# Value weights in halves behind the first rows, and last output tiles held in PSUM, in an encoder layer on 8 cores

## The edit

At the start, the value weights are loaded in two halves, each with its own semaphore, without a wait for row tile 0; SyncE issues the loads of row tiles 2 and later after the first half has landed. ScalarE runs one tiny activation before its first real one.

At the end, the `y` products of tiles 13, 14 and 15 are made behind the last round, are not added to the rows by VectorE, and stay in their PSUM banks, where `y_last` accumulates onto them; one addition then takes the sum. Tiles 13 to 15 get three output buffers of their own. The squares of tiles 10 and 11 go from VectorE to ScalarE, and their final scaling from VectorE to ScalarE and GpSimd. Tile 15 is closed and stored in two column halves. The final norm of tile 14 is scheduled into tile 15's closing steps.

```diff
+HELD = (13, 14, 15)
...
+    def turn_in(self, b, kind, key):
+
         self.bank[kind, key] = b
         self.bank_free[kind, key] = self.emptied_by[b]
         self.emptied_by[b] = (EMPTIED[kind], key)
...
         p.turn_of("y", (t, half))
+        if t in HELD:
+            p.emptied_by[p.bank["y", (t, half)]] = None
+            return
         p.add("x1", (t, half))
         if half and t < 12:
             p.later(0, ("sq3", t), ("eps3", t), ("rstd3", t))
             p.later(1, ("x1n", t), ("x1_t", t), lambda: p.later(2, lambda: ended.add(("x1_t", t))))
 
     def y_last(t, half):
-        p.turn_of("y_last", (t, half))
+        if t in HELD:
+            p.turn_in(p.bank["y", (t, half)], "y_last", (t, half))
+        elif half:
+            p.turn_in(p.bank["o_t", LAST], "y_last", (t, half))
+        else:
+            p.turn_of("y_last", (t, half))
         p.add("x1_last", (t, half))
...
+        if t == 15:
+            p.add("end_x2", (t, half))
+            if not half:
+                p.later(1, ("end_sq4", (t, half)))
+            else:
+                for step in (("end_sq4", (t, half)), ("out", 14), ("store", 14), ("end_eps4", t), ("rstd4", t), ("end_out", (t, 0)), ("end_store", (t, 0)), ("end_out", (t, 1)),
+                             ("end_store", (t, 1))):
+                    p.add(*step)
+        elif half:
             p.later(0, ("x2", t))
-            p.later(0 if t < 12 else 1, ("sq4" if t < 12 else "sq4_last", t), ("eps4", t), ("rstd4", t))
-            if t < 8:
-                p.later(0, ("load_x2", t + 4))
-            p.later(1 if t < 12 else 5, ("out", t), ("store", t))
+            if t < 10:
+                p.later(0, ("sq4", t), ("eps4", t), ("rstd4", t))
+                if t < 8:
+                    p.later(0, ("load_x2", t + 4))
+                p.later(1, ("out", t), ("store", t))
+            else:
+                p.later(1, ("sq4_last", t), ("eps4", t), ("rstd4", t))
+                if t < 12:
+                    p.later(5, ("out_scale", t), ("out_gain", t), ("store", t))
+                elif t < 14:
+                    p.later(5, ("out", t), ("store", t))
...
-        mixed = ("mixed",) + tuple(UNITS.index((h, t // 4)) for h in range(NH) if (h, t // 4) != UNITS[-1])
+        mixed = ("mixed",) + ("rounds",) * (t in HELD) + tuple(UNITS.index((h, t // 4)) for h in range(NH) if (h, t // 4) != UNITS[-1])
...
+    ended.add("rounds")
...
+        ze, za = Carver(ZONE[:], zone_b), Carver(ZONE[:], zone_b, oacc_at)
+        self.GP += [ze.take([128, D], F32) for _ in range(2)] + [za.take([128, D], F32)]
...
+def out_buf(t):
+
+    return t % NGP if t < 13 else t - 10
...
+                pe.wait_ge(ld.v_first, 16)
...
-                ins = mixed_rows(bank, t, half, c, c == chunks[0], c == chunks[-1])
+                ins = mixed_rows(bank, t, half, c, c == chunks[0], c == chunks[-1] and t not in HELD)
             ins.then_inc(sem[kind], 1)
 
         elif kind == "y_last":
             t, half = key
             pe.wait_ge(*done("mix_a", len(UNITS) - 1))
-            mixed_rows(bank, t, half, UNITS[-1][0], True, True).then_inc(sem["y_last"], 1)
+            mixed_rows(bank, t, half, UNITS[-1][0], t not in HELD, True).then_inc(sem["y_last"], 1)
...
+            if t not in HELD:
+                dve.wait_ge(*done("x1", key))
+            elif half == 0:
+                dve.wait_ge(*ld.rows2(t))
             dve.tensor_tensor(out=dst, in0=m.bank[p.bank["y_last", key]], in1=dst, op=ALU.add).then_inc(sem["x1_last"], 1)
...
+        elif kind == "end_x2":
+            t, half = key
+            dst = m.GP[out_buf(t)][:, half * 512:(half + 1) * 512]
+            dve.wait_ge(*done("gated", key))
+            dve.scalar_tensor_tensor(out=dst, in0=dst, scalar=0.5, in1=m.X[out_slot(t)][:, half * 512:(half + 1) * 512], op0=ALU.mult,
+                                     op1=ALU.add).then_inc(sem["end_x2"], 1)
+
+        elif kind == "end_out":
+            t, half = key
+            dst = m.GP[out_buf(t)][:, half * 512:(half + 1) * 512]
+            dve.wait_ge(*done("rstd4", t))
+            dve.scalar_tensor_tensor(out=dst, in0=dst, scalar=m.r4[:, t:t + 1], in1=m.GFIN[:, half * 512:(half + 1) * 512], op0=ALU.mult,
+                                     op1=ALU.mult).then_inc(sem["end_out"], 1)
...
+    act.wait_ge(*done("pool_consts", 0))
+    act.activation(out=m.lamt[:, 7:8], in_=m.mhalf[:], func=AF.Square)
...
+        elif kind == "out_scale":
+            t = key
+            act.wait_ge(*done("rstd4", t))
+            act.activation(out=m.GP[out_buf(t)], in_=m.GP[out_buf(t)], func=AF.Copy,
+                           scale=m.r4[:, t:t + 1]).then_inc(sem["out_scale"], 1)
+
+        elif kind == "end_sq4":
+            t, half = key
+            act.wait_ge(*done("end_x2", key))
+            act.activation(out=m.X[out_slot(t)].bitcast(BF16)[:, half * 512:(half + 1) * 512],
+                           in_=m.GP[out_buf(t)][:, half * 512:(half + 1) * 512], func=AF.Square, scale=1.0 / 32.0,
+                           accum_out=m.ss4_end[:, half:half + 1]).then_inc(sem["end_sq4"], 1)
...
-            if t >= NGP:
+            if NGP <= t < 13:
                 act.wait_ge(*ld.out(t - NGP))
...
+        if block == "v":
+            pool.dma_start(out=m.WB[0][:, 0:4, :].rearrange("p c n -> p (c n)"),
+                           in_=m.win_d[WBLOCK["v"]][:, 0:2048]).then_inc(ld.v_first, 16)
+            pool.dma_start(out=m.WB[0][:, 4:8, :].rearrange("p c n -> p (c n)"),
+                           in_=m.win_d[WBLOCK["v"]][:, 2048:4096]).then_inc(ld.w[0], 16)
+            return
...
-            elif key == "v":
-                pool.wait_ge(*ld.rows(0))
...
+        elif kind == "end_eps4":
+            t = key
+            pool.wait_ge(*done("end_sq4", (t, 1)))
+            pool.tensor_scalar(out=m.v4[:, t:t + 1], in0=m.ss4_end[:, 0:1], scalar1=m.ss4_end[:, 1:2], scalar2=EPS, op0=ALU.add,
+                               op1=ALU.add).then_inc(sem["end_eps4"], 1)
+
+        elif kind == "out_gain":
+            t = key
+            pool.wait_ge(*done("out_scale", t))
+            pool.tensor_tensor(out=m.GP[out_buf(t)], in0=m.GP[out_buf(t)], in1=m.GFIN, op=ALU.mult).then_inc(sem["out_gain"], 1)
...
+            if k == 2:
+                sp.wait_ge(ld.v_first, 16)
...
-            sp.wait_ge(*done("out", t))
-            sp.dma_start(out=m.y_d[t * 128:(t + 1) * 128, :], in_=m.GP[t % NGP]).then_inc(ld.stored[t % NGP], 16)
-
-    for t in range(16 - NGP, 16):
-        sp.wait_ge(*ld.out(t))
+            sp.wait_ge(*done("out_gain" if t in (10, 11) else "out", t))
+            sp.dma_start(out=m.y_d[t * 128:(t + 1) * 128, :], in_=m.GP[out_buf(t)]).then_inc(ld.stored[t % NGP], 16)
+
+        elif kind == "end_store":
+            t, half = key
+            cols = slice(half * 512, (half + 1) * 512)
+            sp.wait_ge(*done("end_out", key))
+            sp.dma_start(out=m.y_d[t * 128:(t + 1) * 128, cols], in_=m.GP[out_buf(t)][:, cols]).then_inc(ld.stored[t % NGP], 16)
+
+    sp.wait_ge(*ld.out(13))
+    sp.wait_ge(*ld.out(14))
+    sp.wait_ge(ld.stored[0], 16 * 7)
```

More of the change, by code:

```diff
@@ L102 @@
 UNIT_END = {UNITS[g["unit"]]: g["end"] for g in GROUPS if g["final"]}
+HELD = (13, 14, 15)
 EMPTIED = {"norm": "norm_max", "max_all": "neg_max", "v": "va", "kq": "kq_out", "gate": "gate_raw", "halo": "halo_raw", "c": "c_raw",
            "h": "u", "g": "g_raw", "b": "gb", "o_t": "mix_a", "y": "x1", "y_last": "x1_last", "pg": "tanh_pg", "pp": "gated"}
+TRANSFERS = ("load_x", "load_gmix", "load_w", "load_consts", "x_t", "load_x2", "load_pt", "load_wout", "load_gains", "load_wg", "x1_t",
+             "store", "end_store")
 LENGTH = {"xn": 1.3, "merge": 1.3, "recip": 0.2, "o_ss": 0.7, "conv_0": 0.5, "conv_1": 0.8, "conv_2": 0.8, "mix_c": 0.7, "x1n": 1.3,
@@ L146, in turn_of @@
         b = self.ring[self.turn]
+        self.bank[kind, key] = b
+        self.bank_free[kind, key] = self.emptied_by[b]
+        self.emptied_by[b] = (EMPTIED[kind], key)
+        self.add(kind, key)
+    def turn_in(self, b, kind, key):
         self.bank[kind, key] = b
@@ L411, in pp @@
         p.add("gated", (t, half))
-        if half:
-            p.later(0, ("x2", t))
-            p.later(0 if t < 12 else 1, ("sq4" if t < 12 else "sq4_last", t), ("eps4", t), ("rstd4", t))
-            if t < 8:
-                p.later(0, ("load_x2", t + 4))
-            p.later(1 if t < 12 else 5, ("out", t), ("store", t))
+        if t == 15:
[7 more added lines that the diff above has]
+        elif half:
+            p.later(0, ("x2", t))
+            if t < 10:
[9 more added lines that the diff above has]
+                    p.later(5, ("out", t), ("store", t))
     def close_last(u):
@@ L613, in __init__ @@
             self.at[kind, key] = count[kind]
-        for kind in count:
+        for kind in (k for k in count if k not in TRANSFERS):
             self.sem[kind] = es.enter_context(nc.semaphore("done_" + kind))
@@ L719, in __init__ @@
```

(38 more changed lines are left out.)

## What the kernel has to compute

```python
h = rmsnorm(x, mix_norm_g)                     # x: (4, 4096, 1024) f32
z = h @ w_in                                   # 1024 -> 4096 columns: q, k, v, gate_attn, B, C, h_conv, gate_conv
# head group A: 4 heads of differential attention, bias -slope*|t-s|
probs = softmax(q1 k1^T * scale + bias) - lam * softmax(q2 k2^T * scale + bias)
o_attn = rmsnorm(probs @ v, subln_g) * (1 - lambda_init) * silu(gate_attn)
# head group B: depthwise convolution of width 3
o_conv = B * conv3(C * h_conv) * silu(gate_conv)
x = x + concat([o_attn, o_conv]) @ w_out
x = x + sigmoid(rmsnorm(x, ple_norm_g) @ w_ple_gate) * (p @ w_ple_proj)
return rmsnorm(x, final_norm_g)
```

## Baseline

| | |
|---|---|
| median of 3 runs | 864.43 us (860.99 to 912.56) |
| profiled execution, time | 862.29 us |
| profiled execution, span of the slowest core (core 6) | 861.3 us |
| spans of the eight cores | 855.3 to 861.3 us |
| granted TensorE clock, by core | 0.980 to 0.991 |
| busy share TensorE, ScalarE, VectorE, GpSimd | 90%, 60%, 52%, 28% |

### Profiler output for the unedited kernel

The page is one execution under the profiler, slowest core; times in us unless marked ns, Lnnn a source line. Parts: engine busy times, 40 slices in busy tenths (PEclk is TensorE's granted clock), DMA queues, the critical chain, the costliest instruction groups (busy, mean ns, idle before and its releaser), DMA issues.

```text
span 861.3 us, 18039 instructions; the slowest of 8 cores (855.3 to 861.3 us)
## 1 busy us (share of the span) xinstructions
PE 773.6 (90%) x6216; PEld 420.7 (49%) x6216; DVE 445.7 (52%) x728; ACT 520.8 (60%) x629; POOL 241.4 (28%) x336
## 2 busy tenths in 40 slices
PE   1999989999999899999989997998989999989893
PEld 0544435575555455555544554554545545544341
DVE  3853434521337554456468566245544455435777
ACT  3344348876557577577455566876767677766133
POOL 2566542222000332220234453031401322050021
PEclk9999999999999899999999999999999999999998
DMA  9950345312600200220000272401211122141032
GB/s 226 276 165 1 80 130 137 81 43 37 117 20 2 50 2 1 99 50 2 1 2 1 51 123 68 93 15 62 63 68 44 25 81 81 62 124 38 25 74 122
DMA packets 46839, 58.97 MB, mean 68 GB/s; under 512 B 35488, under 2 KB 35616, under 8 KB 45472
## 3 DMA queue, kind: packets, MB, share of 16 engines
q1 hardware_dynamic: 43872, 43.66, 17.1%
q0 software_dynamic: 2880, 14.16, 9.4%
HBM read 55.19 MB, written 8.39 MB: 74 GB/s over the span
## 4 chain that ended last, share of the span: by engine, by line
PE 64%; DVE 13%; issue 9%; DMA 5%; POOL 4%; ACT 4%; DVEq 0%; ACTq 0%; POOLq 0%; SPq 0%
PE psR L854 22%; PE psA L990 15%; PE psS L961 9%; PE psS L854 5%; PE psR L859 4%; PE psR L1048 3%; ACT ZONE L1467 2%; DMA SGA<-x 2%; DVE ZONE L1213 2%; DMA WB<-w_in 2%; DVE HT L1385 1%; DVE HT L1391 1%; PE psR L1058 1%; PE psS L957 1%; POOL r L1634 1%
## 5 line engine op out<-in xcount | busy, mean ns | idle before, releaser
L1467 ACT ACTIVATE ZONE<-psS,bias 128x1024 bf16<-128x1024 f32 (+3 forms) x340 | 326.9, 1007 | 135.3 <-PE psS L961 111.7
L990 PE MATMUL psA<-VA,ZONE 128*128 128x129 bf16 x3034 | 221.2, 222 | 10.2 <-DVE ZONE L1224 4.5
L990 PEld LDWEIGHTS psA<-VA,ZONE 128*128 128x128 bf16 x3034 | 193.3, 99 | 68.3 <-issue 24.7
L961 PE MATMUL psS<-QT,KT 64*128 64x512 bf16 (+3 forms) x858 | 134.1, 361 | 9.3 <-ACT ZONE L1467 7.0
L854 PE MATMUL psR<-HT,WB 128*128 128x512 bf16 x536 | 128.0, 382 | 3.8 <-DVE SGA L1288 3.0
L854 PEld LDWEIGHTS psR<-HT,WB 128*128 128x128 bf16 x536 | 47.6, 98 | 74.0 <-issue 26.8
L1467 ACT ACTIVATE ZONE<-psS,bias_own 128x1024 bf16<-128x1024 f32 (+3 forms) x69 | 65.6, 999 | 21.8 <-PE psS L961 15.7
L961 PEld LDWEIGHTS psS<-QT,KT 64*128 64x128 bf16 x858 | 33.3, 94 | 60.9 <-issue 39.7
L1627 POOL TENSOR_SCALAR v<-ss 128x1 f32<-128x1 f32 x32 | 7.1, 222 | 194.3 <-DVE QT L1367 79.7
L1565 POOL TENSOR_SCALAR c<-rs,neglam 128x4 f32<-128x4 f32 x15 | 6.7, 449 | 190.0 <-DVE rs L1241 190.0
L1559 POOL TENSOR_TENSOR MIXC<-KT 128x512 bf16<-128x512 bf16 x32 | 35.2, 1102 | 55.5 <-ACT KT L1436 55.3
(11 more groups left out here) (204 smaller groups left out, 1040.3 us busy)
## 6 DMA issues: line engine op xcount, KB each, us to landing
ZONE<-x SPq DMA_DIRECT2D x24, 512.0 KB, 5.1
y<-HT SPq DMA_DIRECT2D x16, 512.0 KB, 2.6
WB<-w_in POOLq DMA_DIRECT2D x6, 1024.0 KB, 10.5
SGA<-x SPq DMA_DIRECT2D x8, 512.0 KB, 16.4
KT<-x SPq DMA_DIRECT2D x8, 512.0 KB, 4.2
VA<-x SPq DMA_DIRECT2D x8, 512.0 KB, 5.3
HT<-w_g POOLq DMA_DIRECT2D x1, 2048.0 KB, 14.3
ZONE<-w_in POOLq DMA_DIRECT2D x1, 1024.0 KB, 9.7
```

Of the source, the lines that this page charges most:

```text
L961: ins = pe.matmul(m.psS[b][:, j * 512 + s0 * 128:j * 512 + s1 * 128], lhsT=m.KT[64 * j:64 * j + 64, h, kt * 128:(kt + 1) * 128], rhs=m.QT[ ...
L990: ins = pe.matmul(m.psA[bk][:, col * 129:col * 129 + 129], lhsT=m.ET[e][:, j * 512 + sb * 128:j * 512 + (sb + 1) * 128], rhs=m.VA[:, t["h" ...
L1467: act.activation(out=dst.rearrange("p (j q) -> p j q", j=2)[:, :, s0:s1], in_=scores, func=AF.Exp, bias=bias, scale=1.0).then_inc(sem["exp ...
```

## Forecast, written ahead of the run

Attention keeps TensorE busy in the middle and stays as it is, so only both ends change: 2.5 us at the start plus 9 at the end, 11.5 us, from 864.4 to 853 us, range 846 to 859.

## On the chip

The edit saved 0.66% of the run time.

| | before | after |
|---|---|---|
| median of 5 runs | 861.23 us | 856.46 us (855.60 to 857.18) |
| spans of the cores in the profiled run | 855.3 to 861.3 us | 849.0 to 856.1 us |
| granted TensorE clock, by core | 0.980 to 0.991 | 0.983 to 0.990 |

The ratio is 0.9934 with a 95% interval of 0.991 to 0.9958, so the change makes the kernel faster by 0.66%, or 5.7 us of 861. (The median of before given ahead of the prediction, 864.43 us, came from three runs.) One of the five runs before took 912.56 us, in a slower state of the chip; the ratio compares fast runs alone.

A forecast was written before the change was run, and what follows sets the result against it.

The forecast's parts named there:

- The start: Before attention: first value product at 14 to 15 us, up to 6 sooner, mostly given back waiting for key weights; 2.5 us gain.
- The last products sooner: Kernel end: without VectorE's four additions (2.48 us in all), TensorE's last mixed products start about 2.5 us sooner.
- The output tiles: Behind the last products: fewer store waits and less VectorE work bring the last gating product from 852.86 to 846, 7 us.
- the ways to the other side: Accumulations held in six banks and ScalarE's work ahead of tanh stall the end; row traffic delays key weights 3 us: 867 us.
- The closing in halves: After the last gating product: squares, scaling and store of the last tile in halves save about 2 us more.

## Looking back

### Why the prediction was right in direction and range and about double in size

Forecast were 11.5 us less, 853 us with a range of 846 to 859. Measured were 5.7 us less by the ratio (0.9934, interval 0.991 to 0.9958), and a median of 856.46 us. The gain is half of the forecast. That 853 came as near as 3.5 us is in part luck: the forecast started from 864.4 us, 3.2 us above the median of the five runs before.

**The main cause.** The whole gain, within the noise, comes from the steps behind the last attention round. From the last score product (the product of queries and keys) to the end of the span, the eight cores took 60.9 us before and 55.6 us after, 5.3 us less. With the start alone put back, the kernel kept the same ratio (0.9935) and the same 55.6 us. Of the 5.3 us, 2.8 come from two parts that pay only together: output buffers of their own for the last three tiles, and the squares and scaling of tiles 10 and 11 moved off VectorE. With both parts put back the stretch took 58.4 us; with the buffers kept and the work back on VectorE 58.4; with the work moved and three buffers in turn 58.9. The other 2.5 us are what is left by subtraction for the tiles held in PSUM, the closing of tile 15 in halves and the new place of tile 14's final norm. Of these only the holding was undone by a run, and that cost 0.5 us. The stretch behind the last gating product (VectorE's product with the gate), where the halves act, shrank by 1.15.

**The start: given back in full, but mostly not where it was said (2.5 us forecast, none found).** It was said that the first value product would come at 14 to 15 us, and that most of this head start would be given back as a wait ahead of the first key product, since the DMA engines are full and the same bytes must pass. The first value product came at 16.6 us, 3.9 us sooner on the mean of the cores, the first key product 0.5 us later (40.6 against 40.1), and the last score product at 796.5 against 796.3. In the code the first value product waits for both halves of its weights. On core 6 they landed at 12.3 and 15.8 us and it begins at 16.01; on six of the eight cores it begins 0.24 us behind the second half. The head start then shrank before any wait for the key weights. On the mean it was 3.9 us at the first value tile, 2.1 at the second and 0.5 at the eighth; the last 1.0 us went in front of the keys. Core 6 shows the same, before (the second and the eighth value tile on TensorE, and GpSimd's issue of the load of the key weights):

```profile
24.27 1.89 PE L854 MATMUL psS<-WB,HT 128*128 128x512 bf16 x8
24.41 0.60 POOL L1497 DMA_DIRECT2D WB<-w_in  x1
...
37.49 1.89 PE L854 MATMUL psS<-WB,HT 128*128 128x512 bf16 x8
```

and after:

```profile
16.01 3.34 PE L900 MATMUL psR<-WB,HT 128*128 128x512 bf16 x8 [1.49 <-DMA WB<-w_in]
17.19 1.06 ACT L1482 ACTIVATE ZONE<-ZONE 128x1024 bf16<-128x1024 f32 x1 [6.26 <-DMA ZONE<-x]
...
21.09 0.61 PE L922 MATMUL psA<-ident_b,ZONE 128*128 128x128 bf16 x8 [1.74 <-DVE ZONE L1127]
21.59 1.89 PE L900 MATMUL psS<-WB,HT 128*128 128x512 bf16 x8
...
25.80 0.61 POOL L1582 DMA_DIRECT2D WB<-w_in  x1
...
36.35 1.89 PE L900 MATMUL psS<-WB,HT 128*128 128x512 bf16 x8
...
39.56 3.61 PE L900 MATMUL psS<-HT,WB 128*128 128x512 bf16 x15 [0.88 <-DMA WB<-w_in]
```

ScalarE waits 6.26 us for the rows of the third tile, whose load was held back, before it can square them, and so the transposition on TensorE waits 1.74 us for VectorE's third normalized tile. From there on a value tile takes 2.4 us against 2.2 before. In the windows of core 6 (us; busy PE, PEld, DVE, ACT, POOL; clock, DMA share, GB/s) VectorE is busy without a gap from 25 us on, as it was before, and TensorE now has gaps; the DMA engines are at 1.0 throughout:

```profile
15.00:20.00 5.00, 3.34 (x8) 1.02 (x8) 0.44 (x1) 2.30 (x4) 0.74 (x2) 1.00 1.00 327
20.00:25.00 5.00, 3.38 (x26) 1.97 (x28) 4.68 (x6) 3.46 (x7) 3.63 (x6) 1.00 1.01 353
25.00:30.00 5.00, 4.88 (x34) 2.58 (x33) 5.00 (x7) 3.00 (x5) 4.41 (x7) 1.00 1.01 318
30.00:40.00 10.00, 8.89 (x63) 4.78 (x63) 10.00 (x14) 2.22 (x5) 5.14 (x14) 1.00 1.02 219
```

The key weights could not profit from the head start, as their load was issued no sooner: at 24.7 us before and 26.1 after, on the mean of the cores, because it stands in GpSimd's order behind the last step for the sixth row tile. It landed at 39.1 and 40.4 us. After the change, the first key product begins 0.24 us behind that landing on seven of the eight cores; before, on two. In none of the kernels run here was this load issued ahead of 24.2 us.

Holding the rows only trades one load for another. With the hold alone removed, the values began at 20.4 us and the keys at 41.0; with the whole start put back, at 21.1 and 41.1. The Trainium skill says, in "DMA: Bandwidth & Descriptors", section "Issuing engines are not separate DMA queues", that loads started by different engines run on the same 16 DMA engines and interleave. The runs agree: with the row loads of SyncE held back, the value weights issued by GpSimd had landed whole at 16.2 us on the mean, and without the hold at 20.1. Whether the key weights would land sooner if they were issued sooner, or the full DMA engines would take that back too, was not separated: issuing them sooner was not tried.

**The last products sooner: mechanism right, size about right (2.5 us forecast, 1.9 found), but it is not worth its length.** It was said that VectorE's four additions stand ahead of its closing product for the last attention unit, and so ahead of TensorE's last products of the output projection. They no longer do: from the last score product to the first of those last products it took 14.89 us before and 13.00 after. With the holding undone 14.89 us came back, but the rest of the end made up for most of it, and the whole stretch grew only from 55.60 to 56.14 us. So in the changed kernel TensorE's start is not what sets the pace behind it. That this time adds up fully is a step that failed.

**The output tiles: the step that failed most (7 us with the 2.5 in it forecast, 4.2 found).** It was said that the last gating product would come 7 us sooner, 2.5 of it by the sooner last products, so the prediction put 4.5 us on the end of the waits for stores and the relief of VectorE together. Counted from the last score product, the last gating product came at 52.4 us before and 48.3 after, and with both of these parts put back at 51.0: they are worth 2.7 us there. The two are not separate gains: in the chain in which ScalarE and VectorE wait for each other, one alone paid nothing, and both together shortened the whole stretch by 2.8 us. What is left of that chain after both are removed was not counted in the sum; it stands only among the ways to the other side, as ScalarE's new work ahead of its tanh steps. On core 6, VectorE's longest waits behind the last products are these (us in total, times, longest):

```profile
DVE HT L1435 <- ACT HT L1562: 3.0, 3, 1.2
DVE ZONE L1435 <- ACT ZONE L1562: 2.7, 1, 2.7
```

L1562 is ScalarE's tanh. It stands in ScalarE's order behind squares, which wait for VectorE's sums, and behind the new scaling of tile 11. The timeline shows the longest of these waits from its origin:

```profile
830.31 1.23 DVE L1441 SCALAR_TENSOR_TENSOR HT<-HT,KT 128x1024 f32<-128x1024 f32 x1
830.33 1.61 POOL L1728 TENSOR_TENSOR r<-v,mhalf 128x1 f32<-128x1 f32 x1
...
832.04 1.15 ACT L1545 ACTIVATE HT<-HT,r 128x1024 f32<-128x1024 f32 x1 [2.13 <-POOL r L1728]
833.09 1.04 ACT L1539 ACTIVATE KT<-HT 128x1024 bf16<-128x1024 f32 x1
...
834.13 0.57 ACT L1562 ACTIVATE ZONE<-psA 128x512 f32<-128x512 f32 x1
...
834.81 0.69 DVE L1435 SCALAR_TENSOR_TENSOR ZONE<-ZONE,psR 128x512 f32<-128x512 f32 x1 [2.68 <-ACT ZONE L1562]
```

A small power step of GpSimd (L1728) takes 1.61 us beside a sum of VectorE; ScalarE waits 2.13 us for it ahead of its scaling (L1545), then does the scaling and a square (L1539) before the tanh, and VectorE, whose next step needs that tanh, stands idle for 2.68 us. So the moved work gave VectorE less to do and, as this row shows, a wait of 2.68 us behind it. That this wait costs its full length in the end was not shown by a run of its own.

**The closing in halves: size over-estimated (2 us forecast, 1.15 found).** It was said that squares, scaling and store of the last tile in halves save about 2 us. From the start of the last gating product to the end of the span the cores took 8.47 us before and 7.32 after. The chain of square, two small GpSimd steps, scaling and store is kept; only the length of the large steps is halved, and the scaling of tile 14 (1.28 us), the second half sum and both half squares are in it. No run undid the halves alone, so the 1.15 us are read from the trace of the full change.

### What to carry to other kernels

Where several engines alternate on the same tiles, the buffer waits and the load of an engine can be one limit, as they were here: undo each part alone and both together before adding up their gains. A step moved to an engine with idle time stands in that engine's order, and what waits behind it there (here the tanh) can cost part of what was saved. At a start, an earlier first product says little (here 3.9 us sooner, and the next stage 0.5 us later); read the first product of the next stage, and when the load that it needs is issued.

### What the runs showed of the hardware

GpSimd's power step on 128x1 elements took 0.55 us in most of its rows on core 6 and 1.61 us where it began 0.02 us after a 128x1024 sum of VectorE with both operands in SBUF, which took 1.23 us. A step of 0.19 us on the same engine took 1.11 us beside another such sum:

```profile
835.60 1.23 DVE L1441 SCALAR_TENSOR_TENSOR ZONE<-ZONE,KT 128x1024 f32<-128x1024 f32 x1
835.77 1.11 POOL L1710 TENSOR_SCALAR v<-ss 128x1 f32<-128x1 f32 x1
```

The Trainium skill, in "SBUF — State Buffer", section "SBUF: two separate sides", says that VectorE and GpSimd share a pair of ports which is locked by one of them for a whole instruction while the other blocks, and that a VectorE operation with two SBUF inputs does so against a GpSimd operation that reads SBUF. The rows agree: the two GpSimd steps ended 0.05 and 0.4 us after the VectorE sum beside them. The same holds for all such steps that were drawn out on core 6 after the change: four power steps took 1.4 to 1.6 us and ended 0.4 us after such a VectorE operation, and thirteen steps of the 0.19 us kind took 0.4 to 1.1 us and ended 0.05 us after one. No run here took VectorE's sum away to confirm it.
